# Attention heads of a diffusion backbone: roots in pairs, heads normed in place, most rotations moved into the attention

## The edit

The roots of two heads are taken together: their sums stand in PSUM banks 4 and 5, and one Ln and one Exp of 1024 columns cover both. A head is scaled straight into its place in qT or kT, and its rotation works in place. Six rotations (four of the key heads, two of the query heads) stay in the head stage; 14 are queued for the attention, between the modulation blocks, of which now 8 instead of 6 are there. In a step the sine product comes before the scalings. The cosine and sine tables are expanded on the chip from one 128x128 table, in one of the four weight slots, which joins the stream again after the last rotation. The second and third token parts are loaded through the queue of the weights. Squares and modulations of these parts are shared out anew between ScalarE and VectorE. Value projections go two chunks to a bank, those of the context at the end of the stage.

```diff
...
@@ -108,18 +109,35 @@
 
     def pops(self, n):
 
-        while n > 0 and self.fill:
+        while n > 0 and (self.fill or self.small):
+            if not self.fill:
+                kind, x = self.small.pop(0)
+                if kind == "mod":
+                    self.spread(x, 4)
+                else:
+                    self.add("ropeq")
+                    self.fill.extend([("rot", x), None, None, None, ("rotfin", x), None, None])
             x = self.fill.popleft()
             n -= 1
-            if x is not None and x[1] == "end":
+            if x is None:
+                continue
+            if x[0] == "rot":
+                self.add("qk3", x[1], 7)
+            elif x[0] == "rotfin":
+                self.add("qk4", x[1], 7)
+                if x[1] == self.last_rope:
+                    self.held[self.tabslot] = "tabs"
+                    self.free.append(self.tabslot)
+                    self.prefetch()
+            elif x[1] == "end":
                 self.add("modfin", x[0])
                 self.release(x[0])
 
-    def spread(self, b):
+    def spread(self, b, gap=12):
         self.ensure(b)
         self.queued.add(b)
-        self.add("modq", b)
-        self.fill.extend([(b, i) for i in range(32)] + [(b, "end")] + [None] * 12)
+        self.add("modq", b, gap)
+        self.fill.extend([(b, i) for i in range(32)] + [(b, "end")] + [None] * gap)
 
     def drain(self):
...
@@ -158,49 +175,48 @@
             out += [("w2", l, g), ("w1", l, g + 2)] + [e for e in (extras[g + 2] if g + 2 < len(extras) else []) if e[0] == "mod"]
         return out + [("w2", l, 6), ("w2", l, 7)]
 
-    P.stream = front + [("q", b) for b in range(3)] + early + mods + [("wo", 0), ("wo", 1)] + mlp_blocks(0, extras0) \
+    P.stream = front + [("q", b) for b in range(3)] + mods + [("wo", 0), ("wo", 1)] + mlp_blocks(0, extras0) \
         + [("wr", h, i) for h in range(4) for i in range(2)] + [("wro", 0), ("wro", 1)] + mlp_blocks(1, extras1)
     P.hold = 7
     add("front")
     P.prefetch()
     add("setup")
     add("vone")
-    add("tab")
     add("silu")
-    main, aux = Ring([0, 1, 2, 3]), Ring([4, 5, 6])
     add("nsq", 0, tuple(range(8)))
-    add("nstat", 0, aux.next())
+    add("nstat", 0, 6)
     add("nxr", 0, tuple(range(8)))
-    for b in front:
+    for n, b in enumerate(front):
         P.ensure(b)
         add("mod", b, P.bank.next())
         P.release(b)
-    add("x2")
+        if n in (1, 2):
+            add("loadx", n)
+    G["tabslot"] = P.tabslot = P.free.pop(0)
     add("nmd", 0, tuple(range(8)))
-
-
+    add("tables")
+
+
+
+    rope = {12: 8, 13: 9, 16: 0, 17: 1, 22: 18, 23: 19}
+    later = [2, 3, 4, 5, 6, 7] + list(range(10, 18))
+    G["rope"] = [rope[s] for s in sorted(rope)] + later
     extra = {s: [] for s in range(40)}
-    for i, s in enumerate((6, 7, 8)):
-        extra[s].append(("nsq", 1, ((0, 1, 2), (3, 4, 5), (6, 7))[i]))
+    extra[6].append(("nsq", 1, tuple(range(8))))
+    extra[7].append(("nstat", 1))
     for i in range(4):
-        extra[13 + i].append(("nsq", 2, (2 * i, 2 * i + 1)))
-    for t, s in ((1, 8), (2, 17)):
-        extra[s].append(("nstat", t))
-        pieces = []
-        for kcs in ((0, 1, 2), (3, 4, 5), (6, 7)):
-            pieces += [("nxr", t, kcs), ("nmd", t, kcs)]
-        extra[s + 1] += pieces if t == 1 else pieces[:4]
-        if t == 2:
-            extra[s + 2] += pieces[4:]
+        extra[12 + i].append(("nsq", 2, (2 * i, 2 * i + 1)))
+    extra[15].append(("nstat", 2))
+    for t, ss in ((1, (8, 8, 9, 9)), (2, (16, 17, 18, 18))):
+        for i, s in enumerate(ss):
+            extra[s] += [("nxr", t, (2 * i, 2 * i + 1)), ("nmd", t, (2 * i, 2 * i + 1))]
     extra[8].append(("cache",))
-    for i, s in enumerate((9, 10, 11, 12, 14, 15, 16, 18, 20, 21, 22, 23)):
-        extra[s].append(("v", i))
-    for i, s in enumerate((12, 21)):
-        extra[s] += [("drain",), ("spread", early[i])]
-    extra[23].append(("rebank",))
+    for i, (s, bk) in enumerate(((9, 7), (9, 1), (14, 7), (18, 7), (30, 2), (31, 3))):
+        extra[s].append(("v", i, bk))
+    extra[24].append(("rebank",))
     extra[24].append(("release", ("q", 0)))
     extra[28].append(("release", ("q", 1)))
-    extra[30].append(("release", ("q", 2)))
+    extra[31].append(("release", ("q", 2)))
 
     items = []
     short = [dict(h=h, t=2, q0=1024 + p * 256, kcs=[12 + 2 * p, 13 + 2 * p], pair=True, p=p) for p in range(2) for h in range(0, 8, 2)]
@@ -220,7 +236,7 @@
     for m, (n, j) in enumerate(micro):
         first.setdefault(n, m)
     G["first"] = first
-    scores, outs = Ring([0, 2]), Ring([4, 5, 6])
+    scores, outs = Ring([0]), Ring([4, 5, 6])
     late = []
     last_f = {}
 
@@ -257,40 +273,34 @@
     for i in range(6):
         extra[26 + i].append(("score", i))
 
-    for s in range(34):
+    main = Ring([0, 1, 2, 3, 6])
+    for s in range(33):
         if s < 30:
             P.ensure(QK_BLOCK(s))
-            P.pops(7)
             add("qk0", s, main.next())
             G["qbank", s] = P.steps[-1][2]
         if 0 <= s - 1 < 30:
-            add("qk1", s - 1, aux.next())
-        if 0 <= s - 2 < 30:
+            add("qk1", s - 1, 4 + (s - 1) % 2)
+        if s - 1 in rope:
+            add("qk4", rope[s - 1], G["rbank", rope[s - 1]])
+        if s % 2 and 0 <= s - 3 < 30:
+            add("qk2", s - 3, G["qbank", s - 3])
             add("qk2", s - 2, G["qbank", s - 2])
-        if 0 <= s - 4 < 20:
-            add("qk4", s - 4, G["rbank", s - 4])
-        if 0 <= s - 3 < 20:
-            G["rbank", s - 3] = aux.next()
-            add("qk3", s - 3, G["rbank", s - 3])
+        if s in rope:
+            G["rbank", rope[s]] = 7
+            add("qk3", rope[s], G["rbank", rope[s]])
         for e in extra[s]:
             if e[0] == "nstat":
-                add("nstat", e[1], aux.next())
+                add("nstat", e[1], 7)
             elif e[0] == "cache":
                 P.hold = 10 ** 6
                 add("cache")
                 P.prefetch()
             elif e[0] == "v":
                 P.ensure(("q", 2))
-                P.pops(7)
-                add("v", e[1], aux.next())
-            elif e[0] == "drain":
-                P.drain()
-            elif e[0] == "spread":
-                P.spread(e[1])
+                add(*e)
             elif e[0] == "rebank":
-                main.items = [4, 5, 6]
-                aux.items = [7]
-                P.drain()
+                main.items = [6, 7, 2, 3]
             elif e[0] == "release":
                 P.release(e[1])
             elif e[0] == "score":
...
@@ -299,27 +309,18 @@
                 add(*e)
 
 
+    scores.items = [0, 2]
     ahead = 6
-    count = 0
-    stride = (4 * (len(micro) - ahead) + 3 * ahead) // 8
-
-    def place(n):
-        nonlocal count
-        for _ in range(n):
-            if mods and count % stride == stride - 1:
-                P.spread(mods.pop(0))
-            count += 1
+    P.last_rope = later[-1]
+    P.small = [("rot", i) for i in later[:4]]
+    for n, b in enumerate(mods):
+        P.small += [("mod", b)] + [("rot", i) for i in later[4 + 2 * n:6 + 2 * n]]
 
     for i in range(ahead, len(micro) + ahead):
         if i < len(micro):
             score(i)
-            place(1)
         due(i)
-        place(2)
         part(i - ahead, i)
-        place(1)
-    while mods:
-        P.spread(mods.pop(0))
     P.drain()
...
@@ -606,14 +607,15 @@
     kT = bf(24576, 2 * 2048).rearrange("p (h n) -> p h n", h=2)
     V = bf(32768, 16 * 260).rearrange("p (c h n) -> p c h n", c=16, h=2)
     P24 = bf(41088, 12288)
-    cosT, sinT = f32(49280, 1024), f32(53376, 1024)
+    tabs = wsl[:, G["tabslot"], :].bitcast(F32)
+    cosT, sinT = tabs[:, 0:1024], tabs[:, 1024:2048]
     scr = f32(57472, 2048)
-    qn = bf(65664, 2048).rearrange("p (i n) -> p i n", i=4)
-    rq3, t1c = f32(69760, 512), f32(71808, 512)
+    qn = bf(65664, 1024).rearrange("p (i n) -> p i n", i=2)
+    ropetab, t1c = f32(69760, 128), f32(71808, 512)
     maskf = maskt[:].rearrange("p a n -> p (a n)")
-    rq = [rsr[:, 0, :], f32(41088 + 6144, 512), rq3]
-    t1 = [tmr[:, 0, :], tmr[:, 1, :], t1c]
-    t2 = [tmr[:, 2, :], f32(41088 + 4096, 512)]
+    rq = [f32(41088, 1024), f32(41088 + 4096, 1024)]
+    t1 = [tmr[:, 0, :], tmr[:, 1, :]]
+    t2 = [tmr[:, 2, :], f32(65664 + 2048, 512)]
     ntm = [scr[:, 0:512], scr[:, 512:1024], maskf[:, 0:512], maskf[:, 512:1024], maskf[:, 1024:1536]]
     nvst = maskf[:, 0:1024].rearrange("p (j c) -> p j c", j=4)
 
...
@@ -685,15 +688,31 @@
     def h_ready(l, wn, t, kc):
 
         if (l, wn) == (0, 0):
-            dve = t == 0 and kc % 2 == 1
+            dve = kc % 2 == 1 if t == 0 else kc in (0, 2, 4, 5, 7)
         else:
             dve = kc in ((1, 4, 7) if t == 2 else (3,))
         return (NMD if dve else NMA), (l, wn, t, kc)
 
     def sq_ready(l, wn, part, kc):
-        if (l, wn, part) == (0, 0, 0):
```

(162 more changed lines are left out.)

75 lines of the change are left out of this document (29 added, 46 removed).

## What the kernel has to compute

```python
# D=1024; 8 query heads, 2 key/value heads of 128; per core 1024 latent and 2x256 context tokens
def rms_norm(x, g): return x * rsqrt(mean(x*x) + EPS) * g
for i in range(2):                                   # layer 0 attention, layer 1 retention
    shift1, scale1, gate1, shift2, scale2, gate2 = split(silu(cond) @ w_mod[i] + b_mod[i], 6)
    h = rms_norm(x, norm_g[i, 0]) * (1 + scale1) + shift1
    if i == 0:
        q, k, v = split(h @ w_qkv)
        q = rms_norm(q, q_norm); k = rms_norm(k, k_norm)     # per head
        if latent: q = axial_rope(q); k = axial_rope(k)      # x*cos + swap(x)*sin
        # context reads only itself; latent reads 512 cached + 1024 own keys
        o = softmax(q @ k.T * 128**-0.5) @ v
        x = x + gate1 * (o @ w_o)
    else:
        x = x + gate1 * retention(h)
    h = rms_norm(x, norm_g[i, 1]) * (1 + scale2) + shift2
    x = x + gate2 * (square(relu(h @ w1[i])) @ w2[i])
y = rms_norm(x)
```

## Baseline

| | |
|---|---|
| time, median of 3 runs | 1303.32 us (1302.8 to 1303.5) |
| profiled execution, its time | 1303.79 us |
| its span (slowest core) | 1302.7 us |
| spans of the eight cores | 1299.6 to 1302.7 us |
| TensorE busy | 1209.4 us, 93% of the span |
| VectorE, ScalarE, GpSimd busy | 739.2, 545.0, 228.8 us |
| read from and written to memory | 161.24 MB, 11.53 MB |

### Its profile

How to read it: one execution, slowest core, us unless ns; L and a number is a source line. 1 busy time by engine, 2 the same in 40 slices (tenths; PEclk the granted TensorE clock), 3 DMA queues, 4 the chain that set the end, 5 groups by cost and what they waited for, 6 DMA issues and landing times.

```text
span 1302.7 us, 22041 instructions; the slowest of 8 cores (1299.6 to 1302.7 us)
## 1 busy us (share of the span) xinstructions
PE 1209.4 (93%) x7510; PEld 634.2 (49%) x7510; DVE 739.2 (57%) x1257; ACT 545.0 (42%) x829; POOL 228.8 (18%) x308
## 2 busy tenths in 40 slices
PE   1678899999999999999999999999999999999996
PEld 0234466654444444444456666665444444444444
DVE  3266333347566557655675546374675566655657
ACT  1467888847411221122564645454662211122133
POOL 3145100014000000000324232323420000000022
PEclk9989999999999999999999999999999999999998
DMA  9951744410774446566221423324237233231104
GB/s 177 226 102 33 116 80 67 74 26 12 153 117 78 66 66 102 94 98 98 33 33 19 97 41 74 68 47 78 53 66 120 47 61 49 49 65 33 33 16 179
DMA packets 20700, 99.19 MB, mean 76 GB/s; under 512 B 3184, under 2 KB 6256, under 8 KB 10992
## 3 DMA queue, kind: packets, MB, share of 16 engines
q0 software_dynamic: 11696, 75.01, 35.7%
q1 hardware_dynamic: 8896, 22.77, 5.3%
HBM read 161.24 MB, written 11.53 MB: 133 GB/s over the span
## 4 chain that ended last, share of the span: by engine, by line
PE 82%; DVE 5%; DMA 4%; ACT 4%; issue 3%; POOL 0%; DVEq 0%; ACTq 0%; SPq 0%; POOLq 0%
PE ps L970 26%; PE ps L982 20%; PE ps L943 11%; PE ps L996 6%; PE ps L906 4%; PE ps L883 3%; DMA xT<-xin 2%; PE ps L1010 2%; PE ps L1022 2%; DMA wsl<-wqkv 2%; PE ps L834 2%; DVE xT L1362 2%; ACT arena L1115 1%; DVE arena L1354 1%; ACT hT L1115 1%
## 5 line engine op out<-in xcount | busy, mean ns | idle before, releaser
L1115 ACT ACTIVATE arena<-ps 128x512 f32<-128x512 f32 (+1 forms) x328 | 248.9, 772 | 475.0 <-PE ps L970 431.1
L970 PE MATMUL ps<-hT,wsl 128*128 128x512 bf16 x1536 | 337.7, 379 | 0.0
L1362 DVE SCALAR_TENSOR_TENSOR xT<-ps,modT,xT 128x512 f32<-128x512 f32 (+1 forms) x392 | 284.1, 737 | 83.1 <-PE ps L943 53.0
L982 PE MATMUL ps<-arena,wsl 128*128 128x512 bf16 x1152 | 256.7, 378 | 0.0
L1354 DVE TENSOR_TENSOR arena<-arena 128x512 bf16<-128x512 f32 x192 | 131.8, 692 | 194.1 <-ACT arena L1115 194.1
L970 PEld LDWEIGHTS ps<-hT,wsl 128*128 128x128 bf16 x1536 | 148.2, 98 | 178.5
L982 PEld LDWEIGHTS ps<-arena,wsl 128*128 128x128 bf16 x1152 | 106.7, 97 | 126.9
L943 PE MATMUL ps<-arena,wsl 128*128 128x512 bf16 (+1 forms) x640 | 129.3, 361 | 0.0
L789 PE MATMUL ps<-scT,wsl 128*128 128x2 bf16 x640 | 104.3, 165 | 0.0
L1679 POOL DMA_DIRECT2D wsl<-w x32 | 17.1, 533 | 437.3 <-PE ps L970 173.9
L943 PEld LDWEIGHTS ps<-arena,wsl 128*128 128x128 bf16 x640 | 63.1, 99 | 61.5 <-issue 1.2
(11 more groups left out here) (132 smaller groups left out, 1194.4 us busy)
## 6 DMA issues: line engine op xcount, KB each, us to landing
wsl<-w POOLq DMA_DIRECT2D x32, 1024.0 KB, 10.4
wsl<-w_mod POOLq DMA_DIRECT2D x24, 1024.0 KB, 12.0
wsl<-wr POOLq DMA_DIRECT2D x8, 1024.0 KB, 11.2
xT<-xin SPq DMA_DIRECT2D x3, 2048.0 KB, 18.4
yT<-xT SPq DMA_DIRECT2D x8, 512.0 KB, 2.9
wsl<-wqkv POOLq DMA_DIRECT2D x3, 1024.0 KB, 24.9
ns<-rsr SPq DMA_DIRECT2D x11, 256.0 KB, 4.1
wsl<-wo POOLq DMA_DIRECT2D x2, 1024.0 KB, 10.5
```

Of the source, the lines that this page charges most:

```text
L970: ins = mm(ps[:, bk, :], w8(("w1", l, g))[:, kc, oc * 128:(oc + 1) * 128], hT[:, kc, tsl(t)], start=kc == 0, stop=kc == 7)
L982: ins = mm(ps[:, bk, :], w4(("w2", l, g))[:, kc, oc * 128:(oc + 1) * 128], h1[:, G["units", l, g, t], kc, :], start=kc == 0, stop=kc == 3)
L1115: return nc.scalar.activation(out=out, in_=in_, func=func, **kw)
L1362: return nc.vector.scalar_tensor_tensor(out=out, in0=in0, scalar=scalar, in1=in1, op0=op0, op1=op1)
```

## On the chip

The kernel now needs 0.93% less time.

| | before | after |
|---|---|---|
| time, median | 1303.41 us | 1291.61 us (1289.96 to 1292.08) |
| ratio to before, 95% interval | | 0.9907 (0.9895 to 0.9919) |
| span of the slowest core | 1302.7 us | 1288.9 us |
| first value product, slowest core | 159.5 us | 141.7 us |
| last value product, slowest core | 276.1 us | 263.8 us |

Some executions fall into a slower state, in which the cores of one or both dies show a lower granted clock; the medians in this table are over all executions (without its one slow execution the kernel before has 1303.32 us), the ratios and the times of the experiments are those of the fast ones.

The account below looks back on a forecast made before the run. Bound first by transfers, then by a relay of TensorE, VectorE and ScalarE with none always full, then steady attention products with TensorE busiest; -20 us stage + 9 us attention = -11 us, forecast 1292 us, range 1281 to 1304.

Parts of the forecast that it names:

- a head stage that ends about 20 us earlier: Head stage: about 8 us from an earlier head 10 plus 10 to 14 us off the last 20 heads.
- Eight microseconds for the earlier second token part: Head stage: token parts asked for earlier and 1 MB of tables dropped let head 10 start about 8 us earlier.
- Ten to fourteen microseconds off the last 20 heads: Head stage: paired roots, squares and modulations moved to VectorE, 14 rotations and two modulation blocks gone save 10 to 14 us.
- Nine microseconds for the attention: Attention: 64 more modulation products and 14 rotation products cost 7 us, waits on their shared bank 2 us more.
- The 64 modulation products: Attention: 64 added products at 0.06 us each, part of the 7 us for modulation and rotation products.
- I had put 2 us: Attention: 2 us added for waits on the one bank that modulation and rotation products share.
- The strongest way to the other side: Shared bank holds up TensorE about 1 us at each of 22 uses, relay gains only 10 us: 1309 us; slower 0.14.

## Looking back

### Why the prediction was right in its sum, and where its terms were not

The forecast was a head stage that ends about 20 us earlier, an attention that takes 9 us more, and 1292 us in all. Measured are 17.8 us, 5.5 us (on the slowest core) and 1291.6 us. Some 1.5 us of the span came in the stages behind the attention and were not traced. That the sum came out is partly luck: the stage was put 2.2 us too high and the attention 3.5 us too high, and the two errors mostly cancel.

**The main cause is that 14 rotations left the head stage.** With nine of them put back in the changed kernel (and four of the other six at other places of the order) it took 1304.75 us against 1304.77 us for the kernel before on the same chip (ratio 1.0001): on core 4 the stage ended 17.0 us later, the attention took 4.5 us less. The forecast named these rotations only among other things that leave the relay (the stage in which the engines hand each head on to one another), and priced none of them there. How nine rotations come to cost so much is only in part shown. VectorE had 15.2 us more to do with them and the stage grew by 15.6, but VectorE was busy for 70.0 of 111.4 us. TensorE waited 13.9 instead of 3.2 us for the one PSUM bank that rotations, token sums and value projections share and that VectorE frees; the longest of these waits was 4.9 us, behind six squares of VectorE. The forecast had feared that bank in the attention; it is in the head stage that it showed.

**Eight microseconds for the earlier second token part: wrong cause, nearly right size.** The forecast let head 10, the first of that part, start 8 us earlier because the part is asked for earlier. It did start 6.2 us earlier (75.3 instead of 81.6 us). But with the token parts asked for as before the change the kernel still took 1291.69 us. The step that failed was to read the transfer on the chain before as the price of its place in the queue. What the rows show instead is what lies between landing and head 10: before, ScalarE alone squared and modulated the part, and TensorE waited for it (1.8 us ahead of the sum, 1.5 us ahead of head 10). Squares and modulations put back on ScalarE moved head 10 by 2.7 us. With nine rotations put back head 10 started at 82.1 us, later than in the kernel before, so in the changed arrangement the rotations ahead of it matter here too. The remainder is not isolated. One candidate is the megabyte of tables that is no longer loaded: without it the part, asked for as before, was there at its first use at 62.3 us, against a landing at 67.0 us before. The other is the clock: the eight products of the projection right behind the token sums took 3.10 us before, at a granted clock of 0.61, and 1.89 us after, at 1.00.

**Ten to fourteen microseconds off the last 20 heads: right in size.** From head 10 to the first value product the slowest core needed 78.0 us before and 66.4 after, 11.6 less. With nine rotations put back the same stretch took 73.8 us on that core, 7.4 more. The paired roots, which the forecast named first, are a small part: with the same roots as single instructions the first value product came 2.2 us later on core 4 (0.9 on core 0) and the kernel took 1293.55 us. Squares and modulations back on ScalarE, 12.1 us of its time, cost 2.7 us at the end of the stage, all of it already at head 10. So ScalarE, which the change relieved of 16.8 us, does not pace the stage alone.

**Nine microseconds for the attention: 3 too many, in the wrong items.** The 64 modulation products were put at 3.8 us. They cost next to nothing: with all rotations in the stage and the eight blocks in place the attention took 116.5 us, against 116.3 with six blocks before. With 192 products taken out it got only 2.9 us shorter, 0.015 us each, which is 1.0 us for 64. The step that failed was the price: 0.06 us was taken from a value product of 129 columns, while a modulation product has 2. By TensorE's busy time with and without the 192 it takes 0.027 us, and about half of that came through, since TensorE also waits in this stage: 9.9 us ahead of the transposes alone. The 14 rotations cost 5.7 us. Their products (14 x 0.22 = 3.1 us) and the waits that TensorE has for the shared bank in the changed kernel's attention come near that, 6.5 us together; the waits on core 4 (columns: who waits for whom, us in total, times, longest):

```profile
PE ps L939 <- DVE arena L1374: 9.9, 18, 0.9
PE ps L872 <- DVE tmr L1374: 2.3, 4, 0.7
PE ps L808 <- DVE arena L1374: 1.1, 2, 0.7
```

The last two lines, the rotation and modulation products, are 3.4 us in six waits; I had put 2 us. The strongest way to the other side, 1 us at each of 22 uses of that bank, did not come about: VectorE is busy for 55.4 of the 122.2 us, and the bank was late six times. (By the forecast's own terms, 8 and 10 us off and 7 and 22 on, that case comes to 1314 us and not to the 1309 that it states.)

**What stays open.** The kernel before held all 20 rotations in the stage and still was as fast as the new arrangement with 15. There ScalarE did the squares and modulations, and VectorE had only 58.7 us to do in the stage; with 15 rotations and the new sharing it had 70.0. There the rotations took turns with the sums and value projections over three banks, not one. So the move carries the gain in the changed arrangement; moving the rotations alone in the kernel before was not tried. Nor was TensorE's clock isolated: on core 4 the granted clock was 0.93 in the stage before, 1.00 after, and 0.95 with the nine rotations back.

### What to carry to other kernels

Work that sits between two engines of a relay can be worth moving to a later stage where the same engines wait anyway: here nine rotations cost 17.0 us in a stage of 96 us and 4.5 us in the attention. When such work shares a PSUM bank with other steps, look at what the engine that frees the bank does before it. Before a transfer on the chain is given a price, ask what the engine behind it would do with the data earlier; before a product is given a price, take the price from a product of its own shape, and ask whether its engine is what paces the stage. When work is added to VectorE, count what GpSimd runs at the same time, too.

### What was not expected of the hardware

VectorE's instructions get longer while GpSimd works. In the run with nine more rotations in the stage, GpSimd's and then VectorE's timeline of core 4:

```profile
115.19 2.19 POOL L1675 TENSOR_TENSOR arena<-tmr,arena 128x512 bf16<-128x512 f32 x1 [10.25 <-DVE arena L1374]
117.33 2.64 POOL L1675 TENSOR_TENSOR tmr<-arena,wsl 128x512 f32<-128x512 bf16 x2
```

```profile
113.90 0.54 DVE L1379 TENSOR_SCALAR hT<-maskt,gsT,modT 128x512 bf16<-128x512 f32 x1
...
116.16 1.50 DVE L1379 TENSOR_SCALAR hT<-maskt,gsT,modT 128x512 bf16<-128x512 f32 x1
117.58 1.38 DVE L1379 TENSOR_SCALAR hT<-arena,gsT,modT 128x512 bf16<-128x512 f32 x1
118.88 1.64 DVE L1374 TENSOR_TENSOR arena<-xT,rsr 128x512 f32<-128x512 f32 x1
```

The same kind of modulation takes 0.54 us by itself and 1.38 to 1.50 us beside GpSimd; a token scaling, 0.68 us by itself, takes 1.64. GpSimd's sum there takes 2.19 us, while another of its sums in this run takes 1.27 us. The sine products, which read PSUM, stay at 0.69 us. The Trainium skill (SBUF — State Buffer, section "Who interferes with whom") says that VectorE instructions with two SBUF inputs, and copies and tensor_scalar in their two-port modes, share a port pair with GpSimd, and that the later of the two waits. The rows of the token scaling, which has two SBUF inputs, agree with it; those of the modulation do if it runs in such a mode, which the trace does not show.

An instruction of ScalarE on twice the columns takes less than twice the time: Ln 0.69 us for 512 and 1.12 us for 1024. The Trainium skill (ScalarE: Activation LUTs, section "What ACT_TABLE_LOAD costs") gives 280 ns and 0.833 ns a column for an activation with a pointer bias; by it an estimate is 0.71 and 1.13 us, and the rows agree. Two single Ln of 512 columns in a row took 1.26 us in the run that had them, so the pair saves about 0.15 us and not the 0.26 that twice 0.69 would make.

TensorE's clock fell where it waited. Before the change TensorE was busy for 0.75 of the 3 us from 69 to 72 us (core 0), and the eight products that sum the second part's squares then took 3.57 us at a granted clock of 0.50, the 1.2 GHz level; after the change they took 1.89 us at 1.00, the 2.4 GHz level. With nine rotations back, behind the wait of 4.9 us, they took 3.37 us at 0.55.
